# A hybrid decoder layer on eight cores: squares in four column tiles, FFN1's first two chunks over each modulated tile, and two output projection chunks queued ahead of v's end

## The edit

It has two parts.

The head. x is loaded first, in two halves; the eight loads `ada_pe` now hold one tile each of shift and scale for all of D_MODEL, and up chunks 0 and 1 come between them; chunk 2, c_row and chunk 3 (in a fourth place, 7, the buffer of lb and lc) follow, then the two `ada` loads; lc is loaded behind cst. ScalarE squares whole tiles, TensorE sums them with a 32 column part of the mean matrix, each quarter of the tiles into its own 32 partitions of one bank, and a second product adds the quarters up. `mod_tile(t)` multiplies the padded Silu(c) of 32 columns with 256 columns of `w_ada`, again in four column tiles; `turn_mod(t)` adds the quarters and turns the rows. VectorE norms and modulates tile by tile, and TensorE runs chunks 0 and 1 over each tile as soon as it stands. The separate path for the first 8 tokens goes in this stage.

The output chunks. OUT goes into x's columns 80 to 335, OUT + 1 into a slot of its own (`out_slot`, the memory of `whi_c`); both are issued right behind PV + 1. The places of the chunks from PU on rotate, and `whi_late` is ordered anew.

In the diff below, of the blocks on ScalarE and TensorE only the new lines stand; the removed ones are those named above.

```diff
-ADA_PE = list(range(SC1, SC1 + DT)) + list(range(SH1, SH1 + DT))
-ADA_BLOCKS = len(ADA_PE) // 4
+ADA_PE = range(SH1, SC1 + DT)
...
+        nt, mod_rows = h32, [t[:, 0:2 * P] for t in tmp]
+
+
+        ada_pe += overlay([(f"ada_pe{i}", [P, DT, 2 * P], F32) for i in range(2, 7)]) + [ada_pe_last]
...
-        mid_places = (2, 0, 1, 2, 0, 1, 8, 9, 2, 0) + (1, 8) + (9, 3, 4, 5)
-        late_places = (7, 6, 2, 0, 1, 8, 9, 3, 4, 5)
+        mid_places = (1, 2, 0, 1, 2, 0, 8, 9, 1, 2) + (0, 8) + (10, 11, 9, 3)
+        late_places = (7, 6, 4, 5, 1, 2, 0, 8, 9, 3)
 
         def place(c):
             if c < PROJ:
-                return c % RAW
+                return 7 if c == RAW else (c - (c > RAW)) % RAW
...
-                if i >= 2:
-                    sp.wait_ge(ada_done, i - 1)
+                sp.wait_ge(*((ada_done, i - 1) if i >= 2 else (mod_rows_done, i + 1)))
...
+                elif place(c) == 10:
+                    sp.wait_ge(nf_ready, 1)
+                elif place(c) == 11:
+                    sp.wait_ge(m_read, CT)
...
-            for i in range(4):
+            for s in range(2):
+                t = slice(DT // 2 * s, DT // 2 * (s + 1))
+                sp.dma_start(x[:, t], a["x"].rearrange("p (t n) -> p t n", t=DT)[:, t]).then_inc(x_in[s], 16)
+            load_ada_pe(0)
+            load_chunk(0)
+            load_ada_pe(1)
+            load_ada_pe(2)
+            load_chunk(1)
+            for i in range(3, DT):
                 load_ada_pe(i)
-            sp.dma_start(x[:], a["x"].rearrange("p (t n) -> p t n", t=DT)).then_inc(x_in, 16)
-            sp.dma_start(x_g[:], a["x_g"].rearrange("p (t n) -> p t n", t=DT)).then_inc(x_in, 16)
-            for i in range(4, 2 * ADA_BLOCKS):
-                load_ada_pe(i)
-            load_chunk(0)
-            load_chunk(1)
+            load_chunk(2)
             sp.dma_start(c_row[:], a["c"].rearrange("p (c k) -> p c k", c=NC_)).then_inc(c_in, 16)
-            load_chunk(2)
-            sp.dma_start(lc[:], a["s5_c"].rearrange("p (t r c) -> p t r c", t=NT, r=2)).then_inc(lc_in, 16)
+            load_chunk(RAW)
...
-            for c in range(RAW, OUT + 1):
+            for c in range(RAW, OUT):
                 before, after = ada_share(*divmod(c - RAW, HT + DT)) if c - RAW < PROJ else (range(0), range(0))
+                if c == RAW:
+                    load_chunk(RAW + 1)
+                    load_chunk(RAW + 2)
                 load_ada_until(before.stop)
-                load_chunk(c)
+                if c > RAW + 2:
+                    load_chunk(c)
                 load_ada_until(after.stop)
                 if c == DOWN[0]:
                     sp.dma_start(cst[:], a["cst"]).then_inc(cst_in, 16)
+                    sp.wait_ge(*used(RAW))
+                    sp.dma_start(lc[:], a["s5_c"].rearrange("p (t r c) -> p t r c", t=NT, r=2)).then_inc(lc_in, 16)
                     sp.dma_start(b_raw[:], a["s5_b"].rearrange("p (r t c) -> p r t c", r=2, t=NT)).then_inc(bb_in, 16)
                 if c == PV + 1:
+                    load_chunk(OUT)
+                    load_chunk(OUT + 1)
...
+                if j == 0:
+                    act.wait_ge(x_in[m // (DT // 2)], 16)
+                    fn(xr[:, m], x[:, m], ACT.Square).then_inc(sq_ready, 1)
+                    return
...
+            act.wait_ge(sq_used, DT)
+            copy(h32[0][:], tok[0]).then_inc(part_sums_ready, 1)
...
+            read_mod_rows(0)
+            act.wait_ge(ms_ready, 1)
+            fn(rms[:, 0:4], tok[1][:, 0:4], ACT.Sqrt, bias=eps_t[:]).then_inc(root_ready, 1)
+            split_hi(0)
+            hi_tile(0)
+            read_mod_rows(1)
+            hi_tile(1)
             read_mod_rows(2)
+            split_hi(1)
+            hi_tile(2)
             read_mod_rows(3)
+            read_mod_rows(4)
+            for t in range(3, DT - 2):
                 hi_tile(t)
+                read_mod_rows(t + 2)
+            hi_tile(DT - 2)
+            hi_tile(DT - 1)
             act.wait_ge(c_in, 16)
             fn(c_row[:], c_row[:], ACT.Silu).then_inc(c_ready, 1)
+            split_hi(2)
...
-                    if not (j == 0 and f == 0):
+                    if j or f >= 2:
...
-                    act.wait_ge(*((nf_ready, 1), (tok_ready, 4), (tok_ready, 4), (snew_done, 1))[n])
+                    act.wait_ge(*((tok_ready, 4), (tok_ready, 4), (late_done, 4), (snew_done, 1))[n])
...
+            def norm_tile(t):
+                st.mark(stt(out=xr[:, t], in0=x[:, t], scalar=prmv("gain")[:, t:t + 1], in1=pn0, op0=ALU.mult, op1=ALU.mult))
+
+            def modulate_tile(t):
+
+                dve.wait_ge(mod_turn_done, t + 1)
+                sh, sc = mod[:, SH1 + t], mod[:, SC1 + t]
+                st.mark(v.tensor_scalar(sh, mod_turned[:, 0], prmv("bias")[:, SH1 + t:SH1 + t + 1], None, ALU.add))
+                v.tensor_scalar(sc, mod_turned[:, 1], prmv("bias")[:, SC1 + t:SC1 + t + 1], 1.0, ALU.add, ALU.add).then_inc(mod_turn_read, 1)
+                dve.wait_ge(mod_turn_read, t + 1)
+                st.wait()
+                st.mark(v.tensor_scalar(nt[t % 2][:, 0:GB], xr[:, t, 0:GB], sc[:, 1:2], sh[:, 1:2], ALU.mult, ALU.add))
+                v.tensor_scalar(nt[t % 2][:, GB:TOK], xr[:, t, GB:TOK], sc[:, 0:1], sh[:, 0:1], ALU.mult, ALU.add).then_inc(nt_ready, 1)
...
+            norm_tile(0)
+            for t in range(DT):
+                modulate_tile(t)
+                if t < DT - 1:
+                    norm_tile(t + 1)
+                lo_tile(t)
+                if t == 0:
+                    split_lo(0)
+                if t == 4:
+                    split_lo(1)
...
-                    split_lo(UP[j] + f + 1)
                     before, after = ada_share(j, f)
+                    if (j, f) == (0, 0):
+                        ada_products(before)
+                        split_lo(2)
+                        before = range(0)
+                    elif (j, f) != (0, 1):
+                        split_lo(UP[j] + f + 1)
...
+            for m in range(DT):
+                pe.wait_ge(sq_ready, m + 1)
+                q = m % 4
+                mm(tok[0][32 * q:32 * q + 32], prmv("mean")[:, 0:32], xr[:, m], start=(m < 4), stop=(m >= 4)).then_inc(sq_used, 1)
+            pe.wait_ge(cs_ready, 1)
+            def mod_tile(t):
+                pe.wait_ge(ada_pe_in[t], 16)
+                if t >= 2:
+                    pe.wait_ge(mod_rows_read, t - 1)
+                for k in range(DT):
+                    q = k % 4
+                    ins = mm(mod_out[t % 2][32 * q:32 * q + 32], c_pad[:, k], ada_pe[t][:, k], start=(k < 4), stop=(k >= 4))
+                ins.then_inc(mod_rows_done, 1)
+            def turn_mod(t):
+                pe.wait_ge(mod_rows_read, t + 1)
+                if t:
+                    pe.wait_ge(mod_turn_read, t)
+                for w in range(2):
+                    ins = mm(mod_turned[:, w], mod_rows[t % 2][:, P * w:P * (w + 1)], prmv("pick"), start=True, stop=True)
+                ins.then_inc(mod_turn_done, 1)
+            def early_hi(c, t):
+                if t == 0:
+                    pe.wait_ge(hi_ready, c + 1)
+                for part, tiles in enumerate((h_hi_ready, h_lo_ready)):
+                    pe.wait_ge(tiles, t + 1)
+                    for s in range(2):
+                        mm(bank(2 * c + s), up_w(s)(whi[c], t), hl[:, t, part], start=(t == 0 and part == 0), stop=False)
+            def early_lo(c, s, t):
+                if t == 0 and s == 0:
+                    pe.wait_ge(lo_ready, c + 1)
+                ins = mm(bank(2 * c + s), up_w(s)(low(c), t), hl[:, t, 0], start=False, stop=(t == DT - 1))
+                if t == DT - 1:
+                    ins.then_inc(acc_ready, 1)
+            def early_lo_pair(t):
+                for s in range(2):
+                    early_lo(0, s, t)
+            mod_tile(0)
+            pe.wait_ge(part_sums_ready, 1)
+            for c in range(4):
+                ins = mm(tok[1][:, c:c + 1], h32[0][:, P * c:P * (c + 1)], prmv("quad"), start=True, stop=True)
+            ins.then_inc(ms_ready, 1)
+            turn_mod(0)
+            spread_factor(1, range(4))
+            for _ in range(2):
+                mm(own_b, ident, x[:, 0], start=True, stop=True)
+            early_hi(0, 0)
+            mod_tile(1)
+            turn_mod(1)
+            early_lo_pair(0)
+            mod_tile(2)
+            early_hi(0, 1)
+            turn_mod(2)
+            early_lo_pair(1)
+            early_hi(1, 0)
+            mod_tile(3)
+            early_hi(1, 1)
+            early_hi(0, 2)
+            turn_mod(3)
+            early_lo_pair(2)
+            early_hi(1, 2)
+            mod_tile(4)
+            turn_mod(4)
+            for t in range(3, DT - 1):
+                early_hi(0, t)
+                early_hi(1, t)
+                if t < DT - 2:
+                    mod_tile(t + 2)
+                early_lo_pair(t)
+                if t < DT - 2:
```

(20 more changed lines are left out.)

191 lines of the change are left out of this document (65 added, 126 removed).

## What the kernel has to compute

```python
mod = jax.nn.silu(c) @ w_ada + b_ada
sh1, sc1, g1, sh2, sc2, g2, sh3, sc3, g3 = jnp.split(mod[:, None, :], N_MOD, axis=-1)
h = modulate(rmsnorm(x, norm_ffn1), sh1, sc1)            # h * (1 + sc1) + sh1
x = x + 0.5 * g1 * swiglu(h, ffn1_w_in, ffn1_w_out)      # D_MODEL 1024, D_FF 2816
h = modulate(rmsnorm(x, norm_mix), sh2, sc2)
u, q, k, v, g = jnp.split(h @ w_in_mix, IN_SPLITS, axis=-1)
...
x = x + g2 * (jnp.concatenate([s5_out, ret_out], axis=-1) @ w_out_mix)
h = modulate(rmsnorm(x, norm_ffn2), sh3, sc3)
x = x + 0.5 * g3 * swiglu(h, ffn2_w_in, ffn2_w_out)
```

## The kernel as it stood

| | |
|---|---|
| median of 3 runs | 675.01 us (671.3 to 675.12) |
| the profiled execution | 673.18 us |
| span of its slowest core (core 0) | 671.4 us |
| PE busy | 635.9 us (95%) x3514 |
| DVE busy | 531.6 us (79%) x791 |
| ACT busy | 249.0 us (37%) x312 |
| POOL busy | 205.7 us (31%) x278 |
| moved by DMA | 140.09 MB |

### One profiled run, no edit

The page is one execution under the profiler, slowest core; times in us unless marked ns, Lnnn a source line. Parts: engine busy times, 40 slices in busy tenths (PEclk is TensorE's granted clock), DMA queues, the critical chain, the costliest instruction groups (busy, mean ns, idle before and its releaser), DMA issues.

```text
span 671.4 us, 9040 instructions; the slowest of 8 cores (662.7 to 671.4 us)
## 1 busy us (share of the span) xinstructions
PE 635.9 (95%) x3514; PEld 482.3 (72%) x3514; DVE 531.6 (79%) x791; ACT 249.0 (37%) x312; POOL 205.7 (31%) x278
## 2 busy tenths in 40 slices
PE   4799999999999999999999899999999988899995
PEld 0127888888888788888888688987778886566663
DVE  0348988999699899999997747567699648999983
ACT  1336334222211212231222443575040434577762
POOL 0000001999999999996000000060000000000000
PEclk9898999999999999999999989999999989899998
DMA  9994666587665565684646222313382897799950
GB/s 266 330 334 142 217 222 230 173 266 211 224 203 185 205 250 197 243 264 175 246 173 211 88 84 73 119 44 126 98 283 91 272 328 284 254 315 345 337 221 20
DMA packets 20634, 140.09 MB, mean 209 GB/s; under 512 B 2544, under 2 KB 2800, under 8 KB 5488
## 3 DMA queue, kind: packets, MB, share of 16 engines
q1 hardware_dynamic: 20592, 139.52, 61.4%
HBM read 138.61 MB, written 0.90 MB: 208 GB/s over the span
## 4 chain that ended last, share of the span: by engine, by line
PE 77%; DVE 9%; DMA 8%; issue 2%; ACT 2%; SPq 1%; POOLq 0%; DVEq 0%; POOL 0%; ACTq 0%
PE acc L1347 27%; PE acc L1352 14%; PE acc L1505 8%; PE acc L1716 5%; DMA late<-in_ada_pe 4%; DMA raw<-in_down 4%; DVE pn L776 3%; PE acc L1566 3%; PE pn L1716 3%; PE acc L1719 3%; PE acc L1385 2%; PE acc L1450 2%; PE acc L1367 1%; PE pn L1719 1%; ACT whi L507 1%
## 5 line engine op out<-in xcount | busy, mean ns | idle before, releaser
L776 DVE SCALAR_TENSOR_TENSOR pn<-ada,c_row 128x1024 f32<-128x1024 f32 x144 | 182.7, 1269 | 3.5 <-DMA ada<-in_ada 0.3
L1347 PE MATMUL acc<-hl,whi 128*128 128x512 f32 x672 | 164.3, 397 | 0.0
L1347 PEld LDWEIGHTS acc<-hl,whi 128*128 128x128 f32 x672 | 126.7, 188 | 30.8
L507 ACT ACTIVATE whi<-raw 128x2048 fp32r<-128x2048 f32 (+2 forms) x46 | 77.3, 1682 | 54.5 <-DMA raw<-in_down 39.0
L973 DVE TENSOR_TENSOR wlo<-raw,whi 128x2048 fp32r<-128x2048 f32 (+2 forms) x41 | 84.2, 2055 | 11.5 <-ACT whi L507 9.2
L1352 PE MATMUL acc<-hl,wlo 128*128 128x512 f32 x336 | 85.5, 397 | 0.0
L1347 PE MATMUL acc<-hid,whi 128*128 128x512 f32 x308 | 74.5, 397 | 1.0 <-ACT whi L507 1.0
L1352 PEld LDWEIGHTS acc<-hl,wlo 128*128 128x128 f32 x336 | 63.3, 188 | 15.4
L507 ACT ACTIVATE hid<-h 128x512 fp32r<-128x512 f32 x22 | 13.9, 633 | 153.2 <-DVE h L997 153.2
L1347 PEld LDWEIGHTS acc<-hid,whi 128*128 128x128 f32 x308 | 58.0, 189 | 15.5 <-ACT whi L507 1.5
L488 POOL TENSOR_TENSOR hl<-h,hl 128x256 fp32r<-128x256 f32 (+1 forms) x16 | 12.5, 786 | 127.8 <-ACT hl L507 127.5
(11 more groups left out here) (365 smaller groups left out, 1059.5 us busy)
## 6 DMA issues: line engine op xcount, KB each, us to landing
ada<-in_ada SPq DMA_DIRECT2D x36, 1024.0 KB, 6.5
raw<-in_up SPq DMA_DIRECT2D x28, 1024.0 KB, 9.3
raw<-in_down SPq DMA_DIRECT2D x16, 704.0 KB, 7.3
late<-in_up SPq DMA_DIRECT2D x9, 1024.0 KB, 12.4
raw<-in_proj SPq DMA_DIRECT2D x8, 1024.0 KB, 4.9
ada_pe<-in_ada_pe SPq DMA_DIRECT2D x4, 1024.0 KB, 11.6
late<-in_ada_pe SPq DMA_DIRECT2D x4, 1024.0 KB, 28.1
more<-in_up SPq DMA_DIRECT2D x4, 1024.0 KB, 12.2
```

What stands on the lines that cost most here:

```text
L507: return fn(out, in_, ACT.Copy, scale=scale)
L776: ins = stt(out=junk, in0=ada[i % 2][:, k], scalar=1.0, in1=c_row[:, c], op0=ALU.mult, op1=ALU.mult, accum_out=mod[:, ADA_DVE[2 * i + k], ...
L1347: mm(bank(n), w_of(whi[c % HI], t), rhs[:, t, part], start=(t == 0 and part == 0), stop=False)
```

## Timing with the edit

Faster: a run takes 1.1% less time than it did.

The changed kernel takes 665.83 us (median of 4 runs, 665.09 to 668.14) against 675.07 us; the ratio is 0.9894, interval 0.9863 to 0.9926. The quotient of the two medians, 0.986, is the lower end of that interval: of the four runs of the kernel before, three took 675.0 to 675.3 us and one 671.3. By the ratio the gain is 7.2 us, by the medians 9.2. The prediction was 664.0, range 658 to 670. The profiled execution took 665.09 us. Executions in which some cores were granted 0.95 of the full clock or less (679 us and longer) are left out of the medians and ratios here, and with them the first runs of e2, e6 and e7, whose repeats end in b, and all of e8's. Core 0 went from 671.4 us to 662.2; the slowest core is now core 6.

The account below looks back on a forecast made before the run. TensorE bounds the kernel after a head waiting for data. Span 671.4 - 10.8 + 0.5 + 0.5 = 661.6 us, 663.4 with 1.8 around it; 9.8 off the median gives 665.2; forecast 664, range 658 to 670.

Parts of the forecast that it names:

- Landings and the first tile: Head: ada_pe0 lands at 15.3 us, the first modulated tile stands at about 22.5, the first ada load lands at 57.7.
- TensorE's work per tile: Head: 2.8 us for 12 products plus 0.8 for eight f32 products, against 3.25 us of loads per tile.
- The upper bound of the tiles: Head: eight modulation products one after the other take at most 1.8 or 3.6 us a tile, by clock level.
- slow rival: Head: low clock throughout, chunk 1 ends at 91 us, the kernel takes 16 us more, 690; chance 0.03.
- The wait before chunk 2's low half: FFN1: TensorE waits 3 to 4 us for VectorE's split, until 63.9 us.
- ScalarE's and VectorE's fixed order: FFN1: chunk 3's high split comes 17.16 us behind VectorE's start, so chunk 3 starts at about 75.0, 10.8 us gained.
- The clock behind the wait: Chunk 3 of FFN1: slow clock after TensorE's second wait costs 0 to 1.5 us, taken as 0.5.
- TensorE bounds this stage again and the 10.8 pass on: Chunk 3 to the end of FFN1: TensorE sets the pace, so the whole 10.8 us gain is kept.
- VectorE bounds all of FFN1: Rival for FFN1: only VectorE's start counts, 3.9 us gained, 670 us; chance 0.05.
- Now I get some 4: End of FFN1: VectorE's idle time waiting for TensorE, about 4 us after the change against 4.99 before.
- The output chunks: Output projection: queuing its two chunks earlier is worth 0, or 1.3 us more should the issue stall go.
- The 0.5 for PV's load: PV's load, with 3.5 instead of 1.5 loads of 1024 KB behind it: costs 0 to 2 us, taken as 0.5.

Follow-up runs that it names:

- e2: Changed kernel with c_row, the first ada load and c_row's Silu moved earlier so VectorE starts sooner; the repeat took 664.39 us, ratio 0.9895.
- e6: Changed kernel with the modulation's products one after the other in one column tile, not four side by side; the repeat took 685.19 us, ratio 1.0201.
- e7: Changed kernel with ScalarE's high splits moved ahead through the first up stage and VectorE's low split of chunk 3 early; the repeat took 664.46 us, ratio 0.9892.
- e8: Changed kernel with step 4's S5 exponentials and sines moved behind chunk 6's split on ScalarE; 709.98 us, the kernel before 722.96 beside it.

## Review

### Why the prediction was right, and where it was not

**Landings and the first tile: right.** ada_pe0 lands in time for 16.16 (forecast 15.3), the first tile is there at 22.11 (22.5), the first ada load lets VectorE start at 58.54 (57.7).

**TensorE's work per tile: mis-sized.** "TensorE has 12 products ... 2.8 us, and eight f32 products ... I take 0.8", 3.6 in all, a little above a load's 3.25. It is 4.42: 2.9 for the products, 1.00, and the turn of two columns, 0.52, which the sum left out though the change lists it: an instruction that writes two columns is not free. Seven tiles at 0.8 us more are 5.6 of the 6.4 us by which the last tile stood later on VectorE (55.4 against 49), and chunk 1 ended at 61.17, not at 55 to 58, past the 60 that the prediction had named as a sign of being wrong. The upper bound of the tiles was wrong too. It halved 440 ns for eight products, but rows 3 count records, two to a product: 16 x 0.22 = 3.5 us, which the one-tile run measured as 3.57. With that bound a slower kernel would have been a real rival; 685 is what it gives. The prediction's own slow rival (690) rested on the low clock, which didn't come (granted clock 1.00 from 22 to 61 us).

**The wait before chunk 2's low half: did not come,** since chunk 1 ended late. On six cores VectorE's start waited for c_row's Silu, behind the late last tile, and not for the load; on core 6 it started at 60.04, about 1.5 us behind the load.

**ScalarE's and VectorE's fixed order: right.** 58.54 + 17.16 = 75.70; chunk 3 started at 75.75, 10.1 us earlier on core 0 instead of 10.8.

**The clock behind the wait: mis-sized.** I took 0.5; the granted clock was at its lower level in the first products on six of eight cores, 1.3 to 2.8 us each (0.60 of the full clock in core 0's first 3 us), and the filled wait took that away. On cores 1 and 3 the 16 products took 4.01 us behind waits of 2.63 and 3.04 us, at the full level. What I drew from the page TensorE: Matmul & The Clock Gate of the Trainium skill (Part 1), the low level behind a wait, came on six cores and not on the other two. Nor did the low level cost the end anything on most cores, as it filled the wait at chunk 6.

**"TensorE bounds this stage again and the 10.8 pass on": wrong.** This is the step that failed. Of the 10.08 us of core 0 at chunk 3, 8.05 reached the down stage. The prediction followed ScalarE's fixed order to chunk 3 and not to chunk 6, and put the wait there at nothing. Behind gated 4 ScalarE has 5.9 us of its own (hid 4, the exponentials, two table loads, the split). In the kernel before, chunk 6's split was ready 54.4 us behind VectorE's first product and TensorE took it at 57.9, so 3.5 us were to spare; another 1.8 (0.58 and 1.24) VectorE had waited for TensorE ahead of the gated products 2 and 3. That makes 5.3, and TensorE wanted to be 10.8 - 3.9 = 6.9 us nearer to VectorE than before (7.0 measured). So some 1.6 us had to be lost at chunk 6. Two cores waited 1.5 us there, on the others the slow products behind chunk 3 had used up the time. The run with ScalarE's order changed takes 2.9 us more off the distance.

VectorE's idle time was read too small as well: it waited not 4.99 us but 9.3 in all between its first product and the down stage on core 0 (0.58, 1.24, 1.28, 0.29, 0.89 and 4.99), and still 4.1 after the change. That is why the rival "VectorE bounds all of FFN1" didn't come. "Now I get some 4" has no working.

**The output chunks: right,** worth 0. The 0.5 for PV's load was 0 on core 0. The issue stalls didn't go, they were 0.9 us longer on core 0.

**The sum.** 8.05 at the down stage, 0.8 lost up to the second one, 0.5 of it in longer waits for down chunks (0.41 and 1.17 against 1.04), 1.5 and 1.4 regained because the products behind 378.28 and behind 570.14 ran at the full clock level this time (granted clock 1.00 in the 6 us there; 0.72 and 0.76 in the same places before), 0.7 lost between PV and the output stage and 0.2 behind it: 9.23 on core 0, against 9.8 forecast. Terms that were too hopeful (chunk 3, the clock, the wait at chunk 6) met two that nobody forecast. The mean over cores is 6.9, close to the 7.2 of the ratio, and the slowest core's 8.1 to 9.2 because core 0 was the latest of all in that execution before. The time is right to 2 us of 664, more by that luck than by the terms.
